# A two-block transformer kernel: routing on turned tokens that are not yet normed, context turned during the first experts, second experts added to the residual, mLSTM weighted scores one unit ahead

## The diff under test

- Routing: x is turned without its norm, token tile by token tile as each is finished (`turn_rows`); the router matmuls put two or four channel tiles beside each other in the array's columns and a fold matmul adds the parts; the root of the norm multiplies the logits. In block two the shift's part of the logits is added to the router's bias beforehand. Group and experts are chosen by comparing all pairs (`come_before`). The gate values are computed in `gate_values`, which VectorE runs after the first selection matrix. The normed rows for the gather come from ScalarE. GpSimd writes the order of block one's experts.
- Context: it is loaded when the first block's output projection is done, normed and turned between the first gathers, and its half of the first four forget-gate tiles is multiplied around the last scatters of the first experts. The slab for it is loaded one place earlier.
- Norms ahead of the projections of x (first and latent) turn with a diagonal matrix of the roots in place of the identity; a square-root table is asked for at the start and before the norms.
- mLSTM: VectorE multiplies the scores of unit n + 1 by their weights before it finishes unit n.
- Second output projection: token tile outside, column half inside.
- Second experts: the down projection's result is multiplied by the g2 row as it leaves PSUM, on VectorE alone, and is added to x; the end is squares, root and one fused multiplication per token tile.
- Memory is laid out anew; spilled experts use other ring slots.

```diff
+        s.wait_ge(*out1_mm.at(NT - 1, 1))
+        s.dma_start(cx.rearrange("p (t n) -> p t n", t=NT), d["ctx_2"][0].rearrange("(t p) n -> p t n", p=P)).then_inc(*ctx_in.mark(n=16))
...
-        before1 = freed + [None] * (RING_MOE - RING)
+        before1 = freed + [None] * (RING_MOE - RING - 1) + [turned.at("ctx", KD - 1)]
...
+        load(("ff", 0), freed.pop(0), columns2(O_FF))
         sync_spill(s, moe1)
-        load(("ff", 0), freed.pop(0), columns2(O_FF))
...
+        def turn_rows(tag, src, ready, by=None):
+            for k0 in range(0, KD, 4):
                 for t in range(NT):
-                    m = e.transpose(banks[b][:, t * P:(t + 1) * P], src[:, t * D + k * P:t * D + (k + 1) * P], ident)
-                m.then_inc(*turned.mark(tag, k))
-                bank_left[b] = [(channels_a if k % 2 else channels_v).at(tag, k)]
-        def wait_channels(tag):
-            e.wait_ge(*channels_v.at(tag, KD - 2))
-            e.wait_ge(*channels_a.at(tag, KD - 1))
+                    if k0 == 0:
+                        e.wait_ge(*ready[t])
+                    for k in range(k0, k0 + 4):
+                        b = turn_bank(tag, k)
+                        if t == 0:
+                            take_bank(b)
+                        rows_ = src[:, t * D + k * P:t * D + (k + 1) * P]
+                        if by is None:
+                            m = e.transpose(banks[b][:, t * P:(t + 1) * P], rows_, ident)
+                        else:
+                            m = e.matmul(banks[b][:, t * P:(t + 1) * P], rows_, by[:, t, :], start=True, stop=True)
+                        if t == NT - 1:
+                            m.then_inc(*turned.mark(tag, k))
+                            bank_left[b] = [channels(tag, k)]
...
-        def route(moe):
-            tag, nr = moe.tag, moe.nr
-            turn_channels(tag, moe.hx)
-            wait_channels(tag)
+        def route(moe, ready, between):
+            tag, ne = moe.tag, moe.ne
+            turn_rows(tag, x, ready)
+            pad = 32 if tag == "moe1" else 64
+            n_parts = P // pad
+            wv = moe.wr.rearrange("p (k n) -> p k n", k=KD)
             take_bank(0)
-            wv = moe.wr.rearrange("p (k n) -> p k n", k=KD)
+            for kk in range(KD // n_parts):
+                wait_channels(tag, range(kk * n_parts, (kk + 1) * n_parts))
+                for c in range(n_parts):
+                    k = kk * n_parts + c
+                    m = e.matmul(banks[0][c * pad:(c + 1) * pad, 0:T], wv[:, k, :], moe.hr[:, k, :], start=(kk == 0), stop=(kk == KD // n_parts - 1), tile_position=(0, c * pad))
+            m.then_inc(*route_mm.mark(tag, "parts"))
+            bank_left[0] = [routed.at(tag, "parts")]
+            e.wait_ge(*routed.at(tag, "parts"))
+            take_bank(1)
             for t in range(NT):
-                for k in range(KD):
-                    m = e.matmul(banks[0][:, t * nr:(t + 1) * nr], moe.hr[:, k, t * P:(t + 1) * P], wv[:, k, :], start=(k == 0), stop=(k == KD - 1))
-            m.then_inc(*route_mm.mark(tag))
-            bank_left[0] = [routed.at(tag, "logits")]
...
+            bank_left[1] = [routed.at(tag, "logits")]
+            between()
...
             turn_act(N_UNITS1 - 1)
+            wait_channels("ctx")
+            first_forget_gates(0, CTX)
             scatter(N_UNITS1 - 2)
             down(N_UNITS1 - 1)
+            first_forget_gates(1, CTX)
             scatter(N_UNITS1 - 1)
-        route(moe1)
+            first_forget_gates(2, CTX)
+            first_forget_gates(3, CTX)
...
+        def first_forget_gates(j, part):
+            b = FIRST_FF[j]
+            e.wait_ge(*slot_in[SLOT_OF["ff", 0]].at("ff", 0))
+            if part == CTX:
+                take_bank(b)
+            h_ = h_c if part == CTX else h_l
+            for k in range(KD):
+                m = e.matmul(banks[b][:, part * T:(part + 1) * T], chunk("ff", 0)[:, k, j * P:(j + 1) * P], h_[:, k, :], start=(k == 0), stop=(k == KD - 1))
+            if part == LAT:
+                m.then_inc(*gla_mm.mark(0, "ff", j))
+                bank_left[b] = [gla_kneg.at(0, FWD, j)]
...
+        def come_before(rank, values, lower, compare):
+            n_sets, n = values.shape[1:]
+            a, b = (values.unsqueeze(i).to_broadcast([P, n_sets, n, n]) for i in (3, 2))
+            larger, equal = compare[:, :, :, 0:n], compare[:, :, :, n:2 * n]
+            e.tensor_tensor(larger, b, a, ALU.is_gt).then_inc(*v_step.step())
+            step(e.tensor_tensor(equal, b, a, ALU.is_equal))
+            step(e.tensor_tensor(equal, equal, lower.rearrange("p (a b) -> p a b", a=n).unsqueeze(1).to_broadcast([P, n_sets, n, n]), ALU.mult))
+            step(e.tensor_reduce(rank, compare, AX, ALU.add))
...
         def route(moe):
-            tag, ne, tmp, one = moe.tag, moe.ne, moe.tmp, moe.one
-            norm_tokens(tag, x, moe.hx, stat1)
-            leave_channels(tag, lambda k: moe.hr[:, k, :], moe.scale, moe.shift)
-            e.wait_ge(*route_mm.at(tag))
-            bb = moe.bias.unsqueeze(1).to_broadcast([P, NT, moe.nr])
-            e.tensor_tensor(moe.lg, banks[0][:, 0:NT * moe.nr].rearrange("p (t n) -> p t n", t=NT), bb, ALU.add).then_inc(*routed.mark(tag, "logits"))
+            tag, ne, one = moe.tag, moe.ne, moe.one
+            pad = 32 if tag == "moe1" else 64
+            leave_channels(tag, lambda k: moe.hr[:, k, :], moe.scale, lambda k: None)
+            stat = stat1[:, 0:NT]
+            e.wait_ge(*squares.at(tag, NT - 1))
+            e.tensor_scalar(stat, stat, 1.0 / D, EPS, ALU.mult, ALU.add).then_inc(*variance.mark(tag))
+            e.wait_ge(*root.at(tag))
+            e.reciprocal(stat, stat).then_inc(*normed.mark(tag))
+            e.wait_ge(*route_mm.at(tag, "parts"))
+            e.tensor_copy(moe.parts, banks[0][:, 0:T]).then_inc(*routed.mark(tag, "parts"))
+            e.wait_ge(*normed.at(tag))
+            e.wait_ge(*route_mm.at(tag, "logits"))
+            for t in range(NT):
+                i = e.scalar_tensor_tensor(moe.lg[:, t, :], banks[1][:, t * pad:t * pad + moe.nr], stat[:, t:t + 1], moe.bias, ALU.mult, ALU.add)
+                i.then_inc(*(v_step.step() if t < NT - 1 else routed.mark(tag, "logits")))
             e.wait_ge(*routed.at(tag, "logits"))
+            of_group = moe.oh.unsqueeze(3).to_broadcast([P, NT, NG, ne])
+            if tag == "moe1":
+                sets = moe.lg.rearrange("p t (s e) -> p (t s) e", e=ne)
+                rank = moe.rank.rearrange("p (n e) -> p n e", e=ne)
+                come_before(rank, sets, Call("lower4"), moe.compare.rearrange("p (n a b) -> p n a b", a=ne, b=2 * ne))
+                by_set = moe.rank.rearrange("p (t s e) -> p t s e", t=NT, e=ne)
+                step(e.tensor_scalar(moe.oh, by_set[:, :, 0, :], 0.0, None, ALU.is_equal))
+                e.scalar_tensor_tensor(moe.assigned, by_set[:, :, 1:, :], 2.0, of_group, ALU.is_lt, ALU.mult).then_inc(*routed.mark(tag, "assigned"))
+                for j in range(2):
...
+        def gate_values(moe):
+            tag, ne, one = moe.tag, moe.ne, moe.one
...
             step(e.tensor_reduce(place, pairs, AX, ALU.add))
-            step(e.tensor_tensor(pairs, over_experts(place, 1), over_experts(index, 2), ALU.is_equal))
-            step(e.tensor_tensor(pairs, pairs, over_experts(index, 1), ALU.mult))
-            step(e.tensor_reduce(picks[:, 0, :], pairs, AX, ALU.add))
...
+                if q == 0:
+                    overload()
+                    context_roots()
+                    gate_values(moe)
...
-        for n_u, (h, qo) in enumerate(ml_units):
-            sb_ = 2 + n_u % 2
+        def unit_weights(n_u):
+            qo, sb_ = ml_units[n_u][1], 2 + n_u % 2
             for dr in range(2):
                 i4 = (2 * n_u + dr) % 4
                 eb, lat = ex[i4], ml_keys(dr, qo)[2:]
-                row = 32 * dr + h
                 e.wait_ge(*ml_exp.at(n_u, dr))
                 e.wait_ge(*ml_s.at(n_u))
                 spans = [(0, lat[-1] + 1)] if lat[0] == 2 else [(0, 2), (3, 4)]
                 for lo, hi in spans:
                     i = e.tensor_tensor(eb[:, lo * P:hi * P], eb[:, lo * P:hi * P], banks[sb_][:, lo * P:hi * P], ALU.mult)
                     i.then_inc(*(ml_p.mark(n_u, dr) if hi == spans[-1][1] else v_step.step()))
+        unit_weights(0)
+        for n_u, (h, qo) in enumerate(ml_units):
+            if n_u + 1 < len(ml_units):
+                unit_weights(n_u + 1)
+            for dr in range(2):
+                row = 32 * dr + h
...
+                    if gated and q == 0:
+                        overload()
+                        gate_values(moe)
...
-                e.tensor_copy(moe.ysb[:, 0:512], banks[2]).then_inc(*y_v.mark("moe2", q))
+                if q == 0:
+                    e.wait_ge(*row_out.at("g2", 1))
+                for nb in range(2):
+                    half = slice(nb * 512, (nb + 1) * 512)
```

(97 more changed lines are left out.)

396 lines of the change are left out of this document (198 added, 198 removed).

## What the kernel has to compute

```python
def first_block(x, ...):
    ...
        x = x + mix @ w_out[l]
        hf = rms_norm(x, ffn_norm_g[l])
        x = x + hier_moe(hf, router_g_w[l], router_g_b[l], router_e_w[l], router_e_b[l],
                         w_gate[l], w_up[l], w_down[l])
    return x

def hier_moe_2(h, w_group, b_group, w_router, b_router, w_gate, w_up, w_down):
    ...
    g_logits = (tok @ w_group + b_group).astype(jnp.float32)
    g_idx = jnp.argmax(g_logits, axis=-1)
    g_w = jnp.max(jax.nn.softmax(g_logits, axis=-1), axis=-1, keepdims=True)
    ...
    e_logits = e_logits[jnp.arange(n_tok), g_idx]
    top_v, top_i = lax.top_k(e_logits, TOP_K)
    top_w = jax.nn.softmax(top_v, axis=-1) * g_w
    ...
    for e in range(N_EXPERTS_2):
        a = jax.nn.silu(tok @ w_gate[e]) * (tok @ w_up[e])
        out = out + combine[:, e:e + 1] * (a @ w_down[e])
    return out.reshape(bsz, t, d)

def second_block(x, c, ctx, c_ctx, ...):
    ...
        h_lat = rms_norm_2(x, norm1_g[l]) * (1.0 + sc1) + sh1
        h_ctx = rms_norm_2(ctx, norm1_g[l]) * (1.0 + csc1) + csh1
        mix_lat, mix_ctx = token_mixer(h_lat, h_ctx, ...)
        x = x + g1 * mix_lat
        h2 = rms_norm_2(x, norm2_g[l]) * (1.0 + sc2) + sh2
        x = x + g2 * hier_moe_2(h2, ...)
    ...
    return rms_norm_2(x, final_norm_g)
```

## Where the time went without the edit

| what | us |
| --- | --- |
| median of 3 runs (lowest, highest) | 1540.66 (1537.95, 1541.11) |
| the profiled execution, and its span | 1541.8, 1540.0 |
| TensorE matmul busy (share) | 1397.5 (91%) |
| VectorE, ScalarE, GpSimd busy | 496.9, 280.1, 120.7 |
| mean granted TensorE clock, share of full speed | 0.957 |
| router matmuls, each block | 7.00 and 7.03 |
| first channel turned and scaled to last, block one (180.45 to 185.15) | 4.7 |
| matmul busy in 180-200, 360-380, 1020-1040 | 13.28, 8.13, 8.24 of 20 |
| granted clock in the same stretches | 0.50, 0.50, 0.50 |
| DMA share and GB/s in 1020-1040 and 1040-1060 | 0.47, 200 and 0.27, 96 |
| DMA share and GB/s in 1160-1180 | 1.01, 426 |
| DMA share and GB/s in 1280-1300 and 1380-1400 | 1.00, 426 and 1.00, 424 |

### Its profile

One profiled execution on the slowest core, in us unless ns is written; L12 is line 12 of the kernel. 1 busy time (PEld: TensorE's weight loads), 2 busy tenths in 40 slices (PEclk: granted clock), 3 DMA queues, 4 the chain that ended last, 5 costly groups with the idle time before them and its releaser, 6 DMA issues.

```text
span 1540.0 us, 15582 instructions
## 1 busy us (share of the span) xinstructions
PE 1397.5 (91%) x6278; PEld 797.0 (52%) x6278; DVE 496.9 (32%) x1100; ACT 280.1 (18%) x589; POOL 120.7 (8%) x95
## 2 busy tenths in 40 slices
PE   6988858995999999999999899958999999999995
PEld 5744435422466647775467778543444443443341
DVE  1844253323127234527411222141222222122124
ACT  2222111103121212123022320011111111111111
POOL 0400000000235124420000000000000000000000
PEclk9998879996999999999999999958999999999998
DMA  9827066896130213023112333365999999999970
GB/s 392 300 109 322 0 279 267 366 419 255 54 109 1 110 55 109 1 110 109 55 60 104 109 110 126 147 272 230 422 425 427 423 426 426 427 426 425 425 320 28
DMA packets 27627, 353.57 MB, mean 230 GB/s; under 512 B 3324, under 2 KB 3964, under 8 KB 5280
## 3 DMA queue, kind: packets, MB, share of 16 engines
q1 hardware_dynamic: 27552, 352.52, 56.0%
HBM read 351.46 MB, written 1.05 MB: 229 GB/s over the span
## 4 chain that ended last, share of the span: by engine, by line
PE 87%; DVE 7%; ACT 2%; issue 2%; DMA 1%; SPq 0%; DVEq 0%; ACTq 0%
PE bank L749 19%; PE bank L1397 15%; PE bank L1419 7%; PE bank L755 6%; PE bank L1301 5%; PE bank L1373 4%; PE bank L1140 4%; PE bank L1033 3%; PE bank L1431 2%; PE bank L1005 2%; PE bank L956 2%; PE bank L1147 2%; PE bank L1175 2%; PE bank L1289 2%; DVE zone L1706 2%
## 5 line engine op out<-in xcount | busy, mean ns | idle before, releaser
L749 PE MATMUL bank<-zone,ring 128*128 128x256 f32 (+1 forms) x960 | 282.4, 456 | 1.6 <-ACT zone L2150 1.0
L749 PEld LDWEIGHTS bank<-zone,ring 128*128 128x128 f32 x960 | 184.7, 193 | 97.8 <-issue 78.4
L1397 PE MATMUL bank<-ring,zone 128*64 128x512 f32 x544 | 121.0, 601 | 0.0
L1397 PE MATMUL bank<-zone 128*64 128x512 f32 x480 | 105.2, 594 | 0.0
L755 PE MATMUL bank<-ring,zone 128*128 128x512 f32 x224 | 100.1, 608 | 0.0
L1301 PE MATMUL bank<-zone,ring 128*128 128x256 f32 x384 | 84.2, 379 | 0.0
L2086 DVE TENSOR_TENSOR zone<-zone,bank 128x512 f32<-128x512 f32 x16 | 11.0, 689 | 207.9 <-PE bank L1397 207.9
L1397 PEld LDWEIGHTS bank<-ring,zone 128*64 128x64 f32 x544 | 38.6, 139 | 75.6 <-issue 75.6
L1301 PEld LDWEIGHTS bank<-zone,ring 128*128 128x128 f32 x384 | 72.4, 190 | 9.6
L1373 PE MATMUL bank<-zone 128*128 128x128 f32 x512 | 66.3, 285 | 6.7 <-DVE zone L1706 4.7
L755 PEld LDWEIGHTS bank<-ring,zone 128*128 128x128 f32 x224 | 43.3, 195 | 54.5 <-issue 54.5
(11 more groups left out here) (368 smaller groups left out, 1620.6 us busy)
## 6 DMA issues: line engine op xcount, KB each, us to landing
ring<-w_in_dram SPq DMA_DIRECT2D x24, 2048.0 KB, 8.5
ring<-w_gate_dram SPq DMA_DIRECT2D x18, 2048.0 KB, 11.5
zone<-w_down_dram SPq DMA_DIRECT2D x18, 2048.0 KB, 16.9
ring<-w_up_dram SPq DMA_DIRECT2D x16, 2048.0 KB, 13.9
zone<-w_up_dram SPq DMA_DIRECT2D x16, 2048.0 KB, 15.7
zone<-w_gate_dram SPq DMA_DIRECT2D x14, 2048.0 KB, 11.8
ring<-w_down_dram SPq DMA_DIRECT2D x14, 2048.0 KB, 16.5
ring<-w_gate_up_dram SPq DMA_DIRECT2D x10, 2048.0 KB, 11.6
```

What stands on the lines that cost most here:

```text
L749: m = e.matmul(banks[b][:, 0:n], w[:, k, j * P:(j + 1) * P], rhs(k), start=(k == 0), stop=(k == KD - 1))
L1397: m = e.matmul(banks[n][cs, :], moe.hgp[q % 2][:, k, cs], w[c][:, k, :], start=(k == 0), stop=(k == KD - 1), tile_position=(0, c * SLOTS))
```

## Expected

TensorE, busy 91% of the span, was taken as the bound, so only its waits could give time back. Savings 9 + 11 + 18 + 13 + 10 + 2 = 63 us; 1541 - 63 gives 1478 us, range 1462 to 1500.

## On the chip

The kernel now needs 3.5% less time.

The changed kernel takes 1486.77 us (median of 4 runs, 1483.87 to 1490.48) against 1540.88 us before (4 runs, 1537.95 to 1541.40): a ratio of 0.9654, 95% interval 0.9628 to 0.9680, about 54 us less. The profiled execution took 1483.87 us with a span of 1482.0 us, the shortest of the four, so the two spans differ by 58.0 us.

A forecast was written before the change was run, and what follows sets the result against it.

The forecast's parts named there:

- Block two's routing: In block two, from the norm of the last x tile to the first gate/up matmul (41 us): 11 us less.
- gate values ahead of the first eviction: On VectorE between the first selection and the first gather's eviction, they give 2 to 4 us back.
- Block one's routing: In block one, from the norm of the last x tile to the first gate/up matmul (49 us): 9 us less.
- The order of the experts on GpSimd: Part of the strongest way to a slower kernel: computing it outlasts what routing saves; 1550 us, slower 0.04.
- Between the blocks: From last scatter to first projection: context load, norm and turning leave, half the first forget-gate matmuls move in; 18 us less.
- a late forget-gate slab could cost some of it: Between last scatter and first projection: forget-gate weights landing late could cost part of the 18 us; no size given.
- mLSTM: TensorE's 14.3 us of waits in eight pieces for weighted scores vanish when they are ready one unit ahead: 13 us less.
- End: From 1520.83, only squares, root and one fused pass per token stay: about 11 us less, before 0.7 charged; summed as 10.
- Start: At the kernel's beginning, the preloaded table and the diagonal save about 2 us.
- Transfers in the second experts: Second experts load 426 GB/s at full DMA share; an earlier start helps only while transfers start as early as before.
- a slack of about 18 us: Room for the second experts' earlier start, from transfers idle between 1020 and 1060: about 18 us.
- the gated eviction: In the second experts' down projection, evicting serially with the g2 multiplication costs 0.7 us.

## Looking back

### Why the prediction was right in the sum and off in its terms

The forecast was 1478 us, range 1462 to 1500, and faster at 0.95; 1486.77 us was measured. The gain was forecast as 63 us and is 54 (58 between the profiled spans). That the sum came this near is in part luck: set against the stages of the two spans, terms that gave less than forecast add up to 16.4 us and terms that gave more to 11.1.

**The main cause.** TensorE waits less for serial chains of other engines at five places: its time without work fell by 42.2 us (142.5 to 100.3), its busy time by 15.8 (1397.5 to 1381.7), with the mean granted clock up from 0.957 to 0.977. The largest pieces are block two's routing (-17.2 us), the mLSTM (-16.4), the end (-11.3), the stretch around the change of blocks (-9.3) and block one's routing (-5.6). Two were tested by themselves: the mLSTM part alone made the kernel before 16.5 to 22.8 us faster, its stage 16.4 us shorter (what lies above 16.4 is outside that stage); and with normed rows turned again in both routings the path from x to the first gate/up matmul grew by 4.6 and 5.7 us. The other pieces are read from the two traces and were not tested apart.

**Block two's routing, forecast 11 us, measured 17.2.** The forecast was that turning x un-normed, packed router matmuls and a shorter choice bring the selection 13 us sooner. The mechanism was right and the size too small. The first rank matmul came 25.4 us after x was complete before and 9.7 us after it now (1003.76 to 1029.12, 974.74 to 984.46). The router matmuls went from 7.03 us to 1.90 for the packed ones, 0.44 for the copy and 0.67 for the fold; the VectorE choice from 8.1 to 3.8 us. From the chains of waits, before and after:

```profile
1013.97 7.03 PE bank L980 x32
1029.12 0.64 PE bank L988 x2
```

```profile
977.47 1.90 PE bank L1026 x16
984.46 0.43 PE bank L1041 x2
```

The forecast subtracted 13 us up to the selection where 17.8 came. It gave no size to two things: turning and scaling the channels took 5.3 us before and 2.7 now, and the rank matmuls 2.4 and 0.9. The clock granted in the turning was 0.50 before and 1.00 now; how much of this the clock made and how much the new order of the work was not separated. It also took 2 to 4 us off for gate values ahead of the first eviction; from the first gather to the first gate/up matmul the cost is only 0.6 us here (11.4 to 12.0).
The Trainium skill, "TensorE: Matmul & The Clock Gate", section "Part 3: Packing small matmuls — row/col tiling", says that matmuls at different tile positions run concurrently in the array. This trace agrees: eight packed matmuls of 256 columns (16 entries, two positions) took 1.90 us, where eight unpacked ones of 256 columns, a forget-gate tile at full clock, take 3.45. The 7.03 us of the old router are no measure of the packing alone: they are 32 entries of 36 columns at 0.50 of full clock, with weight loads busy for 6.9 us of them.

**Block one's routing, forecast 9 us, measured 5.6.** Selection came 16 us sooner, more than the 13 forecast. What failed is the step that only 2 to 4 us would be given back, by the gate values on VectorE: 10.5 us were (27.0 us from the first gather to the first gate/up matmul instead of 16.5). The gate values before the first eviction cost 1.8 us, just under the forecast. The context's turning between the first two gathers, put down to the gain of the gap between the blocks and not charged here, cost 4.9 us; and two more half gathers ran at half clock, 3.77 us each instead of 2.04, after a routing in which TensorE had been busy for 5.6 of 16.5 us. Moving the turning behind the first gate/up matmuls brought those 4.7 us sooner and the next ones 1.35 us later, and left the ratio where it was within the noise (0.9667, 0.9638 to 0.9696, against 0.9654, 0.9628 to 0.9680): the turning costs 5 to 6 us of the path wherever it was put. The order of the experts on GpSimd, which the forecast named as a danger, held nothing up: TensorE's waits for the first experts' gate/up slabs are 1.8 us in all, 2.0 before.

**Between the blocks, forecast 18 us, measured 9.3: the largest miss.** The forecast was that the context's load, norm and turning leave the gap, and half of the first forget-gate matmuls fills it. The gap did close: from the end of the last scatter to the first latent projection it took 26.6 us before, and 9.2 now (16.1 less the 6.9 in which TensorE multiplies the context's half). What failed is a term put at nothing: "a late forget-gate slab could cost some of it" was said without a price. A size was off too, and the other way: the context's half of those matmuls was put at about 7 us, and it is 13.8 us (four tiles of 3.45), work that only changes its place. The slab is requested when the last unit's gate/up matmuls release its slot, at 328.78, while the DMA share is 1.02 (328.8 to 346.5), and lands at 346.5. The kernel placed the first of these matmuls ahead of the last two scatters, so TensorE stood 10.1 us in front of work that was ready, then ran the first tile at half clock (6.0 us instead of 3.45). With these matmuls behind the last scatter the kernel took 1471.9 us, ratio 0.9545 instead of 0.9654, and the latent's forget gates started 11.1 us sooner, which makes 20 us of this stage.

**mLSTM, forecast 13 us, measured 16.4.** The forecast took the 14.3 us that the profile puts down as waits for the weighted scores and left a remainder. Those rows leave out what the break itself cost: a unit's value matmuls took 3.31 us in two pieces before (1.31 and 2.00) and take 3.03 in one, so the stage fell by 2.05 us for each of eight units (128.9 to 112.5 us in all), where the longest of those waits is 1.8.

**End, forecast 11 us, measured 11.3.** Right in mechanism and size. Between the last scatter and the end stood the g2 row, four passes of 1.24 us, squares, a table load of 1.28 us and two more passes for each token tile. Now:

```profile
1473.38 0.70 DVE x L2236
...
1474.10 1.15 ACT zone L2691 x2
...
1475.58 1.28 DVE zone L2263
1477.39 1.28 DVE zone L2263
```

(The chain of waits of the changed kernel at its end.) One add, squares, and one fused pass (L2263) per token tile. The square-root table is loaded ahead of the last scatter, at 1457.1, off the chain. The Trainium skill, "ScalarE: Activation LUTs", section "What ACT_TABLE_LOAD costs", gives about 1283 ns for such a load; the trace before agrees, with 1.28 us for the one that stood in the chain.

**Start, forecast 2 us, measured a loss of 0.5.** The projections did begin 3.4 us sooner (15.33 instead of 18.77). The step that failed is that this would reach the end: the modulation slab lands at 48.72 in the kernel after, and TensorE waits 5.8 us for it, where before it came to those matmuls at 49.45 and found the slab there; the DMA share from 29 to 49 is 1.03 now and was 0.89. TensorE then runs 64 entries in 6.34 us where they took 3.59. The other changed kernels that were profiled show this wait too (5.2 to 6.6 us).

**Transfers in the second experts.** The forecast feared that they would eat the earlier start once a slack of about 18 us was used up, and gave no working for the 18: the DMA shares of 0.47 and 0.27 between 1020 and 1060 leave about 25 us of idle transfer time. They did not eat it: the stage took 474.6 us against 475.1, with the DMA share at 1.01 from 1040 to 1400 and only 0.35 from 1000 to 1010. The routing gave 17.2 us, less than either figure, so the limit itself was not tried. The 0.5 us hide two parts: the first gate/up matmuls took 13.88 us instead of 15.63 (mean granted clock in them 0.89 before), and the rest of the stage 1.3 us longer, where the forecast had charged 0.7 for the gated eviction.

### What to carry to other kernels

Before moving work in front of other work that is ready, price its latest input: here 10 us of a slab's landing stood in front of two scatters, and with the matmuls behind them the next stage began 11 us sooner, as much as one of the larger parts of the change gave. A router's norm scale can go behind the matmul that it commutes with, which lets the turning start while squares and root are still computed (about 5 us for each routing here, the slower clock behind the wait included), and multiplications for the next unit can be put ahead of the finish of this one when two engines alternate. An earlier start is worth nothing if the next stage waits for a transfer that was already at full rate: here the first projections began 3.4 us sooner at a DMA share of 1.03, and the stage ended 0.5 us later.

### What the runs showed of the hardware

The clock that TensorE was granted changed the size of several terms. In block one's routing the windows of the kernel after show 0.50 or 0.51 of full clock from 184 to 215, the lower of its two levels (1.2 of 2.4 GHz), after TensorE had been busy for 1.1 us of the 4 before; 16 gather matmuls took 3.77 us where they take 2.04 at 1.00. After a pure wait of 10.1 us for a slab the first forget-gate tile took 6.00 us instead of 3.45. The same routing of block two got different clocks in different executions: the first gate/up matmuls of the second experts took 13.88 us in the kernel after and 15.60 in the one with the context turned later, with an equal program there. Executions of the changed kernel spread over 6.6 us (1483.87 to 1490.48), their mean clock going from 0.977 in the shortest to 0.970 in the longest; with the 10.1 us wait removed the four executions lay within 3.0 us (1470.71 to 1473.68), all at 0.979 or 0.980. The two other changed kernels, which keep the wait (10.2 us), spread over 7.6 and 7.1 us. With four executions each this is a sign, and not shown to be the wait's doing.
